# Attention product as 512-column matmuls on alternating column halves, pool projection in two pieces

**Profiler page.** How to read it: one execution, slowest core, us unless ns; L and a number is a source line. 1 busy time by engine, 2 the same in 40 slices (tenths; PEclk the granted TensorE clock), 3 DMA queues, 4 the chain that set the end, 5 groups by cost and what they waited for, 6 DMA issues and landing times.

```text
span 1394.2 us, 18814 instructions
## 1 busy us (share of the span) xinstructions
PE 1342.0 (96%) x6515; PEld 879.9 (63%) x6515; DVE 1137.1 (82%) x1112; ACT 897.8 (64%) x816; POOL 238.8 (17%) x160
## 2 busy tenths in 40 slices
PE   6998995999999999999999999999999999999995
PEld 5787453666666666666666666666666666666663
DVE  6246137799999999999999999999999999999995
ACT  5133104577777777777777777777777777777774
POOL 2100001111111111111111111111111111111110
PEclk9999995999999999999999999999999999999998
DMA  7003813999999999999999999999999999999984
GB/s 248 1 1 117 338 61 140 356 375 374 373 380 377 373 376 379 376 372 378 381 373 376 380 377 369 381 377 374 374 374 377 379 378 372 379 380 376 369 301 136
DMA packets 121345, 452.26 MB, mean 324 GB/s; under 512 B 6725, under 2 KB 9594, under 8 KB 121322
## 3 DMA queue, kind: packets, MB, share of 16 engines
q1 hardware_dynamic: 113802, 425.80, 80.4%
q0 software_dynamic: 6464, 21.96, 6.6%
q10 hardware_dynamic: 1056, 4.19, 0.8%
HBM read 434.22 MB, written 17.71 MB: 324 GB/s over the span
## 4 chain that ended last, share of the span: by engine, by line
PE 95%; DMA 2%; DVE 2%; ACT 1%; issue 1%; ACTq 0%; SPq 0%; POOL 0%; POOLq 0%; DVEq 0%
PE bank L1233 52%; PE bank L1241 26%; PE bank L1159 4%; PE bank L1009 3%; PE bank L1077 2%; PE bank L1029 2%; PE bank L1036 2%; PE bank L1219 1%; DMA wout<-in_w_out 1%; PE bank L1099 1%; PE bank L1098 0%; DMA hx<-sums 0%; PE bank L1107 0%; PE bank L1108 0%; DMA sums<-y_both,to_row 0%
## 5 line engine op out<-in xcount | busy, mean ns | idle before, releaser
L826 DVE TENSOR_TENSOR ring_low<-ring,high_of 128x2048 fp32r<-128x2048 f32 x388 | 868.0, 2285 | 61.2 <-ACT high_of L603 61.2
L603 ACT ACTIVATE high_of<-ring 128x2048 fp32r<-128x2048 f32 x388 | 713.4, 1914 | 0.0
L1233 PE MATMUL bank<-high_of,x_split 128*80 128x512 f32 x2080 | 526.4, 395 | 0.0
L1233 PEld LDWEIGHTS bank<-high_of,x_split 128*80 128x80 f32 x2080 | 303.8, 149 | 162.6 <-issue 1.9
L1241 PE MATMUL bank<-ring_low,x_split 128*80 128x512 f32 x1040 | 285.0, 396 | 0.0
L500 POOL TENSOR_TENSOR pace<-steps 1x1 f32<-1x1 f32 x67 | 84.5, 1261 | 1098.9 <-ACT y_both L671 550.5
L1233 PE MATMUL bank<-high_of,act_split 128*80 128x512 f32 x1024 | 258.6, 394 | 0.0
L1233 PEld LDWEIGHTS bank<-high_of,act_split 128*80 128x80 f32 x1024 | 148.8, 148 | 92.1 <-issue 13.0
L1241 PEld LDWEIGHTS bank<-ring_low,x_split 128*80 128x80 f32 x1040 | 151.7, 148 | 81.5 <-issue 0.7
L671 ACT ACTIVATE y_both<-bank,gate_c 80x512 f32<-80x512 f32 x64 | 40.3, 680 | 163.7 <-PE bank L1241 163.7
L1241 PE MATMUL bank<-ring_low,act_split 128*80 128x512 f32 x512 | 139.2, 393 | 0.0
(11 more groups left out here) (185 smaller groups left out, 728.9 us busy)
## 6 DMA issues: line engine op xcount, KB each, us to landing
ring<-in_w_gate SPq DMA_DIRECT2D x66, 2048.0 KB, 10.4
ring<-in_w_up SPq DMA_DIRECT2D x64, 2048.0 KB, 10.4
ring<-in_w_down SPq DMA_DIRECT2D x64, 2048.0 KB, 9.7
ring<-in_w_in SPq DMA_DIRECT2D x2, 2048.0 KB, 16.6
wout<-in_w_out SPq DMA_DIRECT2D x2, 2048.0 KB, 13.5
bias_use<-bias_rows SPq DMA_DIRECT2D x196, 3.0 KB
hx<-in_x SPq DMA_DIRECT2D x4, 512.0 KB, 4.2
sums<-hx ACTq DMA_DIRECT2D x1, 2048.0 KB, 8.2
```

The lines of the kernel that those rows point to most:

```text
L603: s.activation(half_unit(high_of[buffer], p), half_unit(ring[ring_of[u]], p), ACT.Copy).then_inc(high_set, 1)
L826: v.tensor_tensor(half_unit(ring_low[at], p), half_unit(ring[at], p), half_unit(high_of[buffer], p), ALU.subtract).then_inc(low_set, 1)
L1233: mm(bank[first_bank + h][0:CAP, :], x[:, k0 + k, :], wh[:, k, h * COLS:(h + 1) * COLS], start=first and k == 0 and x is high, stop=False)
```

**Starting point.**

| | before |
|---|---|
| median of three runs | 1394.2 us |
| lowest to highest | 1394.12 to 1395.97 us |
| profiled execution: its time | 1395.94 us |
| profiled execution: its span | 1394.2 us |
| TensorE busy | 1342.0 us (96%) |
| VectorE busy | 1137.1 us (82%) |
| ScalarE busy | 897.8 us (64%) |
| chain that ended last, TensorE's share | 95% |
| granted TensorE clock, mean | 0.979 |

**Task.**

```python
u = rms_norm(h, norm_mix_g)
q, k, v, p_in = split(u @ w_in + b_in)   # 8 query heads of 64, 2 key/value heads, 512 pool channels
# each query sees 16 meta keys and a band of two 64-token chunks
s = where(valid, q @ concat(k_meta, k_band).T * scale, NEG)
p = sink_softmax(s, sink)                # sink enters the maximum and the denominator
a = p[..., :16] @ v_meta + p[..., 16:] @ v_band
pm = (causal window means of p_in - p_in) @ w_pool * pool_scale
h = h + concat(a, pm) @ w_out
h = h + moe_ffn(rms_norm(h))             # top 4 of 32 experts
return rms_norm(h)[:, 16:]
```

**Change tried.** The product of a tile is made of four calls instead of sixteen: each call takes all four heads of one key/value head, 512 columns. The calls alternate between the two halves: prev of half 0, prev of half 1, own of half 0, own of half 1. All of them stand behind the scores of tile m+1. The pool projection's chunk m+1 is cut: two of its eight contraction steps (6 of 24 matmuls) stand ahead of the scores of tile m+1, six (18 matmuls) behind the product of tile m. Chunk 0 stands whole ahead of the loop. `attended` now counts two per tile.

```diff
--- before.py
+++ after.py
@@ -778,7 +778,7 @@
                                        in1=pT[:, g, META:L], op0=ALU.mult, op1=ALU.subtract).then_inc(diff_set, 1)
 
             def mix_out_of(m):
-                dve.wait_ge(attended, m + 1)
+                dve.wait_ge(attended, 2 * m + 2)
                 v.tensor_copy(mixT[:, 0:4, m * P:(m + 1) * P], bank[7][:].rearrange("p (c q) -> p c q", c=4)
                               ).then_inc(mix_set, 1)
 
@@ -1029,9 +1029,9 @@
                     i = mm(dst, lhs(k), rhs(k), start=k == 0, stop=k == KC - 1)
                 return i
 
-            def project_split(dst, w, c):
-
-                for k in range(KC):
+            def project_split(dst, w, c, chunks):
+
+                for k in chunks:
                     for of_w, of_u in ((0, 0), (1, 0), (0, 1)):
                         i = mm(dst, w[of_w][:, k, c * P:(c + 1) * P], u_parts[of_u][:, k, :],
                                start=k == 0 and of_w + of_u == 0, stop=k == KC - 1 and of_u == 1)
@@ -1099,22 +1099,23 @@
                     i = mm(dst[:, PREV:KEYS], q, kT[rows, m * P:(m + 1) * P], start=False, stop=True)
                 i.then_inc(scored, 1)
 
-            def attend(m, g):
-
-                pe.wait_ge(probsT_set[g], 2 * m + 2)
-                for c in range(HALF):
-                    dst = bank[7][64 * g:64 * g + 64, c * P:(c + 1) * P]
-                    mm(dst, v_prev[0:PREV, m, 64 * g:64 * g + 64], probsT_prev[g][:, c, :], start=True, stop=False)
-                    i = mm(dst, v_own[:, m, 64 * g:64 * g + 64], probsT_own[g][:, c, :], start=False, stop=True)
-                return i
+            def attend(m):
+
+                for part in range(2):
+                    for g in range(2):
+                        dst = bank[7][64 * g:64 * g + 64, :]
+                        if part == 0:
+                            pe.wait_ge(probsT_set[g], 2 * m + 2)
+                            mm(dst, v_prev[0:PREV, m, 64 * g:64 * g + 64], probsT_prev[g], start=True, stop=False)
+                        else:
+                            mm(dst, v_own[:, m, 64 * g:64 * g + 64], probsT_own[g], start=False, stop=True
+                               ).then_inc(attended, 1)
 
             scores(0)
+            pe.wait_ge(split_low, 6)
+            project_split(bank[4][:], wp_parts, 0, range(KC)).then_inc(proj, 1)
             for m in range(NT):
 
-                pe.wait_ge(split_low, 6)
-                if m:
-                    pe.wait_ge(p_set, m)
-                project_split(bank[4][:], wp_parts, m).then_inc(proj, 1)
                 for g in range(2):
                     pe.wait_ge(probs_set, 2 * m + g + 1)
                     prev, own = (bank[5], bank[6]) if g == 0 else (bank[0], bank[1])
@@ -1122,12 +1123,15 @@
                         tr(prev[0:PREV, c * P:(c + 1) * P], probs[:, HALF * g + c, 0:PREV])
                         i = tr(own[:, c * P:(c + 1) * P], probs[:, HALF * g + c, PREV:KEYS])
                     i.then_inc(probs_T, 1)
+                if m < NT - 1:
+                    pe.wait_ge(p_set, m + 1)
+                    project_split(bank[4][:], wp_parts, m + 1, range(0, 2))
+                    scores(m + 1)
                 if m:
                     pe.wait_ge(mix_set, m)
-                attend(m, 0)
+                attend(m)
                 if m < NT - 1:
-                    scores(m + 1)
-                attend(m, 1).then_inc(attended, 1)
+                    project_split(bank[4][:], wp_parts, m + 1, range(2, KC)).then_inc(proj, 1)
 
             def pooling(g):
 
```

**Forecast.** TensorE's own sequence was taken to bound the attention stage up to the last projection chunk, which releases the output-weight load. Three products ahead of it at 1.6 us each save 4.8 us, giving 1389.4 us, range 1388.0 to 1391.6.

**Outcome.** The kernel needs nearly the same time, 0.47% less.

The changed kernel takes 1387.23 us (median of five, 1387.13 to 1390.94) against 1394.29 us (median of five of the kernel before, two more than in the table above): 7.06 us faster, ratio 0.9953 with a 95% interval of 0.9938 to 0.9967. The forecast was 1389.4 us with a range of 1388.0 to 1391.6.

What follows compares the result with a forecast made beforehand.

Steps and rivals of the forecast that it cites:

- the two column halves of the attention product run at the same time: Attention product: calls of the two halves placed next to each other overlap, so a product takes 1.8 us plus about 0.3.
- this lies on the path: Attention stage: TensorE sets the pace; work removed ahead of the last projection chunk counts, for three of four products.
- wide calls alone bring little: Attention product: a 512-column matmul is two instructions of some 0.45 us; eight in a row take about 3.5 us.
- a saving of 1.6 us a tile: Attention product: 1.7 us saved a tile by overlapping halves, less 0.1 for cutting the projection; three tiles give 4.8 us.
- cutting the projection in two: Pool projection chunk, split around the next tile's scores: a cost of 0.1 us a tile.
- everything behind the last projection chunk only shifts: After the attention stage: work removed there hides under the output-weight load, whose 4.58 us wait stays; everything merely shifts.
- order makes the overlap: Attention product: every call must stand next to one of the other half; a product then takes four instruction lengths, 1.8 us.
- the softmax keeps up: Transposes of half 1: TensorE arrives at 111.1, probabilities are ready at 110.57; no wait, only half a us of slack.
- The scenario by which the time could have gone up: No overlap at 512 columns, late VectorE copy, second softmax delayed about 1 us in two tiles: about 1396 us; slower 0.03.
- 1393.5 for no overlap: Attention product: if the halves merely do not overlap, without the softmax delays, the kernel takes 1393.5 us.

**Why the gain was foreseen and its size was not.**

**Main cause: the two column halves of the attention product run at the same time.** The product of a tile has one half for each key/value head, on output partitions 0 to 63 and 64 to 127. Before, the scores of the next tile stood between them, and each half took 1.9 us, 3.79 us a tile. With the halves as neighbours their matmuls start at most 0.01 us apart and a product takes 1.87 us. With the same work and the same placement, but three full-width matmuls between the halves, the kernel took 1393.52 us where it took 1387.35 with the halves together (one behind the other in the program) on the same chip, and the stage from the first transposes to the end of the projection was 6.15 us longer. This step of the prediction was right.

**That this lies on the path, and that wide calls alone bring little: right.** Three of four products stand ahead of the last projection chunk, which releases the load of the output weights. From transposes to transposes a tile took 15.37 us before and 13.43 after, as a mean of three tiles in traces without a wait there. The fourth product stands behind that chunk: in the changed kernel its halves overlapped only in part, 2.64 us (121.68 to 124.32), because the second half's probabilities were still being copied until 122.41, and TensorE waited another 3.76 us for the load behind it. With wide calls alone, halves still apart, the stage stayed at 46.2 us and the kernel at 1394.45 us beside 1394.31 for the kernel before.

**The step that was mis-sized: a saving of 1.6 us a tile, measured 1.94.** The prediction took 0.45 us an instruction and 0.3 us for entering and leaving, 2.1 us a product. It took 1.87 us: the starts lie 0.43 us apart in the steady part (101.17 to 101.60), which leaves 0.15 us for entering and leaving. A further 0.1 us was charged for cutting the projection in two; the saving on the product alone, 3.79 - 1.87 = 1.92 us, is already as large as that of the tile, 15.37 - 13.43 = 1.94, so no cost of the cut is seen. Three tiles: 5.8 us in place of 4.8. By itself this gives 1388.4 us, still inside the range of 1388.0 to 1391.6.

**The step that failed: that everything behind the last projection chunk only shifts.** This step took the time out of the range. The gap between the end of the last projection chunk and the output projection, in which TensorE ends up waiting for the load of the output weights, was to stay as it was. It shrank from 11.7 us (11.8 in a second trace) to 10.3 (10.7 in a second trace). The DMA queue that the views name instruction moved 13 packets of 16 KB in the changed kernel's execution (0.21 MB). That they bring TensorE's program is read from the runs with unused matmuls: instructions added to TensorE's program moved the packet from 153 us to 132, 129 and 116. Before, one fetch fell into the gap, at 133 us, beside the load; the wide calls make TensorE's program 144 instructions shorter ahead of the last tile (24 matmuls and as many weight loads fewer in each of three tiles: 6419 of each in the whole execution in place of 6515, over four tiles), and the fetch fell elsewhere, at 110 and 153 us. With the changed kernel's calls kept and 144 unused instructions put into TensorE's idle time at the start, the fetch was back in the gap, at 129 us, and the gap was 11.65 us; with 112 or 224 of them it was outside, at 132 and 116 us, and the gap was 10.54 and 10.43 us. Over all traces, with the fetch in the gap it was 11.78 us in the mean, without it 10.47: 1.3 us more. The load lands in 16 parts, and TensorE waits for the last: with the fetch, 15 parts were as early as without it (the 15th at 10.08 to 10.36 us from the start of the gap, against 9.91 to 10.35) and one came at 11.51 to 11.77 in place of 10.15 to 10.56. So with the fetch, a packet of 1.02 to 1.06 us, one of 16 parts comes late; how the packet holds it up the traces don't show.

**The sum as measured:** 5.8 us of stage and 1.3 us of gap make 7.1, against 7.06 us between the medians. That they agree so closely is partly luck: the interval of the ratio, 0.9938 to 0.9967, is 4.6 to 8.6 us, and the parts rest on a few traces. Executions of one kernel spread by several us: the changed kernel ran from 1384.18 to 1391.37 us on one chip, and its two traces reach the first transposes at 79.07 and 83.27 us. This spread goes with the granted clock. A straight line through the executions of all kernels here, with one slope and a level for each kernel, gives 1.1 us more for a mean granted clock lower by 0.001 and leaves 0.6 us. Read off at a clock of 0.980, an estimate, the kernel before takes 1394.4 to 1394.6 us and the changed one 1387.0 to 1387.3, 7.1 to 7.6 apart.

**That order makes the overlap: wrong, without cost.** The prediction asked for every call to stand next to one of the other half. With all calls of one half ahead of all of the other, the kernel took 1387.35 us and the pairs still started 0.01 us apart.

**That the softmax keeps up: right.** The probabilities of the second half are ready at 107.05 us and TensorE reaches their transposes at about 107.3. The slack was 0.25 us, half of what the prediction had. The scenario by which the time could have gone up (no overlap, late copy, waits in the softmax) didn't come; even with the halves kept apart there was no wait in the second and third tile. That kernel took 1393.52 us, and the prediction had 1393.5 for no overlap; this is luck in part, as its gap was 10.28 us in place of 11.72 and its stage 0.75 us longer than before.

**What stays open.** Narrow calls that alternate gave the short product (1.92 us) and the long gap (11.91), and yet took 1391.15 us, 3.8 more than 1387.35 with wide calls. At a clock of 0.980, by the same line, they take 1388.6 us against 1387.1, the 1.5 us of the gap; so the rest of the distance went with the clock, and there too the overlap is worth 5.8 us against the kernel before. Wide calls alone had the short gap (10.61) and no shorter median; at that clock they take 1393.5 us, 0.9 less than the kernel before. Between 36 and 56 unused matmuls, with and without the fetch in the gap, the same estimate gives only 0.4 us (1388.3 and 1387.9) where the gaps differ by 1.2. So in whole times the fetch shows as 0.4 to 1.5 us, and its 1.3 us are shown for the gap alone. Where slow stretches of the clock fell in the executions that weren't traced isn't known.

**What to carry to other kernels.**

Where two matmuls use 64 of TensorE's columns each and write different halves of the partitions, put nothing of full width between them: here two halves together took 1.87 us, where one alone took 1.86 to 1.9, and their exact order (1387.35 us one behind the other, 1387.23 alternating, on two chips) mattered as little as their width (1.92 us with narrow calls). Where one half's operands were not ready, in the last tile, the two took 2.64 us. Look for pairs like these at the seams of a timeline, where one tile's second half meets the next one's first. Here 144 instructions fewer moved the instruction fetches against everything behind them; a fetch beside a load that TensorE waits for went with 1.3 us more of that wait, as one of the load's 16 parts landed at 11.51 to 11.77 us in place of 10.15 to 10.56, and 112, 144 or 224 unused instructions gave or took it. When executions spread by several us, compare them at the same granted clock before looking for a cause in the change.

**What the runs showed that wasn't expected.**

- TensorE started matmuls out of the program's order: with all four instructions of half 0 ahead, the first of half 1 started at 100.16 us and the third of half 0 at 101.06.
- One instruction fetch of 16 KB in the wait for the output weights goes with 1.3 us more until their use (means of four and seven traces, 11.78 and 10.47 us); with it one of the load's 16 parts is late (11.51 us or later, against 10.56 or earlier) and the other 15 are not.
- The granted clock fell to about half, 0.50 to 0.58 of full speed in the views, in different places in executions of one kernel. In the kernel before it was 0.51 from 70 to 75 us in one trace, where TensorE had just idled 0.78 us ahead of the scores, and 1.00 there in another, with the same idle time. In the changed kernel it was low from 16 to 20 us (0.58), and in a second trace there (0.50) and again from 73 to 80 (0.51). The same kernel reached its first transposes at 79.07 and 83.27 us, and its two spans differ by as much, 1385.4 and 1389.6 us.

The changed kernel from 12 to 20 us in two stretches; TensorE was busy 2.72 us of the first, at a clock of 1.00, and 3.18 us of the second:

```profile
12.00:16.00 4.00, 2.72 (x16) 2.25 (x16) 3.70 (x8) 1.87 (x5) 0.00 (x0) 1.00 1.07 378
16.00:20.00 4.00, 3.18 (x4) 1.51 (x5) 2.83 (x6) 3.15 (x3) 0.00 (x0) 0.58 1.06 388
```
